# Earlier issue of three weight loads, wider update operands and new stage orders in an eight-core decoder trunk

## The diff under test

Three parts. The fourth output weight moves from slot 3 to slot 8 and, with the first half of the gate weight, from head 7 to head 6; the gate's second half moves from `w1` to `w0` of head 7, and the projection weight from slot 6 at `w0` to slot 3 at `w1` (first pass, HGRN2 layers). The operands of the update matmul `su`, which were 16 partitions high, become 128 high, with zeros in the added partitions, written in head 0 of each HGRN2 layer of the second pass. Both HEAD strings are new.

```diff
--- before.py
+++ after.py
@@ -215,12 +215,12 @@
 
 
 HEAD = (
-    "qq0+ vz4 ktr1 ve4 att0 am0 ra0 tp1- vz5 rb0 rs0 ra1 re0 ve5 qf0+ rs1 vz6 qs0+ att1 "
-     "rb1 am1 ra2 qr0+ re1 vz7 ve6 ve7 qq1+ rs2 qt0+ qf1+ ra3 tl0 rs3 vz0+ rb2 vz1+ qk0+ "
-     "qs1+ re2 ve0+ tp0 ve1+ vz2+ qr1+ rb3 qt1+ w0 re3 ve2+ vz3+ ve3+ tl1 ktr0+ w1 qk1+",
+    "qq0+ vz4 ve4 ktr1 att0 am0 tp1- ra0 rs0 vz5 rb0 re0 att1 ra1 ve5 qf0+ rs1 vz6 qs0+ "
+     "qr0+ am1 rb1 ra2 re1 ve6 vz7 ve7 rs2 qq1+ qt0+ qf1+ ra3 vz0+ rs3 rb2 vz1+ qk0+ qs1+ "
+     "ve0+ re2 tl0 tp0 vz2+ ve1+ qr1+ rb3 qt1+ re3 ve2+ w0 vz3+ w1 tl1 ve3+ qk1+ ktr0+",
     "vz4 sprep att0 ve4 tp1- am0 ra0 w0 rs0 ktr1 qq0+ vz5 rb0 su0 re0 ve5 qf0+ su1 qs0+ "
-     "ra1 so qq1+ rs1 att1 qr0+ rb1 ra2 su2 sb+ am1 vz6 re1 tl0 ve6 rs2 qf1+ qt0+ su3 vz7 "
-     "w1 rb2 ra3 qk0+ vz0+ ve7 rs3 ve0+ su4 qs1+ vz1+ re2 ve1+ tp0 su5 qr1+ ktr0+ su6 rb3 "
+     "ra1 rs1 att1 so qq1+ qr0+ rb1 ra2 su2 sb+ am1 vz6 re1 tl0 ve6 rs2 qf1+ qt0+ su3 vz7 "
+     "w1 rb2 ra3 qk0+ vz0+ ve7 rs3 ve0+ su4 qs1+ vz1+ re2 ve1+ tp0 su5 ktr0+ qr1+ su6 rb3 "
      "re3 sfin q2+ vz2+ su7 vz3+ ve2+ ve3+ qt1+ vz8+ ve8+ tl1 w2 qk1+",
 )
 WHOLE = ("sb", "sprep", "q2", "so", "sfin")
@@ -228,7 +228,9 @@
 
 def wo_slot(i, p, a, b):
 
-    return (1, 3, 8, 4)[2 * a + b] if p == 1 and i % 2 == 0 else 2 * a + b
+    if i % 2 == 1:
+        return 2 * a + b
+    return ((0, 1, 2, 8), (1, 3, 8, 4))[p][2 * a + b]
 
 
 def loads(i, p, h, word):
@@ -247,12 +249,13 @@
     if p == 0:
         if word == "w0" and 2 <= h <= 4:
             yield wo[(h - 2) // 2][h % 2]
+        if word == "w1" and h == 6:
+            yield wo[1][1]
+            yield "w", (("wg", i, p, 0), 4)
         if word == "w0" and h == 7:
-            yield wo[1][1]
-            yield "w", (("wp", i, p), 6)
-            yield "w", (("wg", i, p, 0), 4)
+            yield "w", (("wg", i, p, 1), 5)
         if word == "w1" and h == 7:
-            yield "w", (("wg", i, p, 1), 5)
+            yield "w", (("wp", i, p), 3)
     elif h == 6 and word == "w2":
         yield wo[0][0]
         yield wo[1][1]
@@ -467,7 +470,7 @@
             Sb = sa("Sb", [128, NSB, 256], BF16)
             ssq = sa("ssq", [128, 2, 9])
             rr = sa("rr", [128, 9])
-            vs = sa("vs", [16, 256], BF16)
+            vs = sa("vs", [128, 256], BF16)
             szs = sa("szs", [16, 256], BF16)
             ogs = sa("ogs", [16, 256], BF16)
             osb = sa("osb", [16, 256])
@@ -486,7 +489,7 @@
             snb = sa("snb", [128, 16, 256], BF16)
             og = sa("og", [128, 8, 256], BF16)
             kT = sa("kT", [128, 8, 128], BF16)
-        Am = C45[0:16, :].bitcast(BF16).rearrange("p (a c) -> p a c", c=128)
+        Am = C45[:, :].bitcast(BF16).rearrange("p (a c) -> p a c", c=128)
         with ExitStack() as eb:
             def sbb(name, shape, dt=F32):
                 room[0] += int(np.prod(shape[1:])) * (4 if dt == F32 else 2)
@@ -1129,7 +1132,7 @@
                     if SMP[c] > 1:
                         act.wait_ge(s_r, R[("su",) + sample_before(c) + (7,)])
                         done(("so",) + sample_before(c))
-                    nc.scalar.copy(out=vs[:, :], in_=ring[slot(key)][0:16, 0:256]).then_inc(s_va, 1)
+                    nc.scalar.copy(out=vs[0:32, :], in_=ring[slot(key)][0:32, 0:256]).then_inc(s_va, 1)
                 elif v_by_act(p, lt):
                     act.wait_ge(s_r, R[key])
                     if before(c) is not None:
@@ -1445,6 +1448,10 @@
                 pp = ring[slot(key)]
                 dve.wait_ge(s_r, R[key])
                 dve.wait_ge(s_amk, SMP[c] - 1)
+                if h == 0:
+                    nc.vector.memset(vs[32:64, :], 0.0)
+                    nc.vector.memset(vs[64:128, :], 0.0)
+                    nc.vector.memset(Am, 0.0)
                 cp(out=kkST[:, :], in_=pp[0:16, 0:128])
                 if SMP[c] > 1:
                     done(("so",) + sample_before(c))
@@ -1469,7 +1476,7 @@
                 done(("sprep",) + c)
                 if SMP[c] > 1:
                     dve.wait_ge(s_og, OG[sample_before(c) + (8,)])
-                stt(out=osb[:, :], in0=vs[:, :], scalar=qks[:, 0:1], in1=ring[slot(key)][0:16, 0:256], op0=ALU.mult, op1=ALU.add).then_inc(s_e[slot(key)], 1)
+                stt(out=osb[:, :], in0=vs[0:16, :], scalar=qks[:, 0:1], in1=ring[slot(key)][0:16, 0:256], op0=ALU.mult, op1=ALU.add).then_inc(s_e[slot(key)], 1)
 
             def sfin(i, p, h):
                 c = (i, p, h)
@@ -1662,7 +1669,7 @@
                     pool.wait_ge(d_so[t], stored(i, t))
                 if kind == "wbv" and p == 1 and t == 0:
                     pool.wait_ge(d_so[5], stored(i - 1, 5))
-                if kind == "wo" and t == 3:
+                if kind in ("wo", "wp") and t == 3:
                     if i % 2 == 0:
                         pool.wait_ge(s_qt, QB[i, p, 7, 0])
                         pool.wait_ge(s_kk, QB[i, p, 7, 0])
@@ -1732,7 +1739,7 @@
                 pool.wait_ge(*free(("sprep",) + c))
                 if SMP[c] > 1:
                     pool.wait_ge(s_r, R[("su",) + sample_before(c) + (7,)])
-                tt(out=Am, in0=kkST[:, :].unsqueeze(1).to_broadcast([16, 16, 128]), in1=csb[0:16, C_ID:C_ID + 16].unsqueeze(2).to_broadcast([16, 16, 128]), op=ALU.mult).then_inc(s_amk, 1)
+                tt(out=Am[0:16], in0=kkST[:, :].unsqueeze(1).to_broadcast([16, 16, 128]), in1=csb[0:16, C_ID:C_ID + 16].unsqueeze(2).to_broadcast([16, 16, 128]), op=ALU.mult).then_inc(s_amk, 1)
 
             def tl(i, p, h, q):
                 c = (i, p, h)
```

## What the kernel has to compute

```python
def hgrn2_mixer(h, s0, w_in, lb, g_norm, w_out):
    proj = h @ w_in
    q, f, i, z = jnp.split(proj, [D_MODEL, 2 * D_MODEL, 2 * D_MODEL + D_INNER], axis=-1)
    ...
    o, S = hgrn2_chunkwise(q, k, v, logf, s0)     # samples: S = f * S + k v^T, o = q S
    o = rmsnorm(o, g_norm).reshape(B, L, D_INNER).astype(h.dtype)
    return (o * jax.nn.silu(z)) @ w_out, S

for i in range(DEPTH):
    hn = rmsnorm(h, norm_mix[i])
    ...                                           # y, S = hgrn2_mixer(...) in even layers
    h = h + y
    gate = jax.nn.sigmoid(rmsnorm(h, norm_ple[i]) @ w_ple_gate[i])
    h = h + gate * (p[i] @ w_ple_proj[i])
```

## Baseline

| | before |
|---|---|
| time, median of 3 runs | 2813.81 us |
| profiled execution, time | 2831.17 us |
| its span on the slowest core | 2830.1 us |
| TensorE matmul busy | 2563.8 us (91%) |
| VectorE busy | 1747.7 us (62%) |
| ScalarE busy | 1342.8 us (47%) |
| GpSimd busy | 650.7 us (23%) |
| mean granted clock, cores 0 to 3 / 4 to 7 | 0.974 / 0.963 |

### Profiler output for the unedited kernel

One profiled execution on the slowest core, in us unless ns is written; L12 is line 12 of the kernel. 1 busy time (PEld: TensorE's weight loads), 2 busy tenths in 40 slices (PEclk: granted clock), 3 DMA queues, 4 the chain that ended last, 5 costly groups with the idle time before them and its releaser, 6 DMA issues.

```text
span 2830.1 us, 48478 instructions; the slowest of 8 cores (2775.7 to 2830.1 us)
## 1 busy us (share of the span) xinstructions
PE 2563.8 (91%) x14956; PEld 1254.0 (44%) x15234; DVE 1747.7 (62%) x2855; ACT 1342.8 (47%) x3159; POOL 650.7 (23%) x890
## 2 busy tenths in 40 slices
PE   4999899998998899997899899979989998999887
PEld 2444344444454444443444444434534444544443
DVE  3666345755776455755788744566468886446654
ACT  4666255324676365335555535622345554373223
POOL 1334110001344110012344421000224444200002
PEclk9889899999999999998999999999999999999999
DMA  6583451821584252734677724275057776045621
GB/s 134 79 128 63 75 92 37 144 49 23 109 141 74 52 105 49 130 95 133 164 196 189 237 70 87 50 122 111 1 123 185 193 208 209 11 94 96 115 61 46
DMA packets 61705, 302.89 MB, mean 107 GB/s; under 512 B 7056, under 2 KB 13456, under 8 KB 37520
## 3 DMA queue, kind: packets, MB, share of 16 engines
q0 software_dynamic: 31552, 188.79, 37.9%
q1 hardware_dynamic: 29904, 110.98, 11.5%
HBM read 427.38 MB, written 61.15 MB: 173 GB/s over the span
## 4 chain that ended last, share of the span: by engine, by line
PE 68%; DVE 11%; issue 8%; DMA 6%; ACT 5%; POOL 1%; DVEq 0%; ACTq 0%; SPq 0%; POOLq 0%; another core or an unknown queue 0%
PE pR L1017 14%; PE pR L830 12%; PE pR L931 12%; PE pR L1005 7%; PE pR L802 7%; PE pR L955 7%; DMA w<-lnraw 2%; DMA w<-WG 2%; PE pTr L786 2%; PE pP L969 1%; DVE C L1348 1%; PE pP L860 1%; DVE htok L1293 1%; DVE w L1462 1%; PE pO L877 1%
## 5 line engine op out<-in xcount | busy, mean ns | idle before, releaser
L830 PE MATMUL pR<-w,hn 128*128 128x512 bf16 (+1 forms) x2112 | 521.8, 392 | 13.5 <-DMA w<-WAVZ 7.9
L1017 PE MATMUL pR<-hn,w 128*128 128x512 bf16 x1993 | 462.1, 384 | 38.9 <-DVE C L1586 36.0
L931 PE MATMUL pR<-w,gT 128*128 128x512 bf16 x1989 | 470.1, 387 | 10.0 <-DMA w<-WO 4.5
L1066 ACT ACTIVATE junk<-hx 128x1024 bf16<-128x1024 f32 x144 | 152.2, 1057 | 426.3 <-DVE hx L1484 250.3
L830 PEld LDWEIGHTS pR<-w,hn 128*128 128x128 bf16 (+1 forms) x2176 | 205.2, 100 | 258.1 <-issue 85.1
L1017 PEld LDWEIGHTS pR<-hn,w 128*128 128x128 bf16 x2048 | 195.8, 99 | 258.1 <-issue 48.9
L931 PEld LDWEIGHTS pR<-w,gT 128*128 128x128 bf16 x2048 | 200.8, 100 | 242.4 <-issue 25.9
L1293 DVE SCALAR_TENSOR_TENSOR htok<-hx,rsn,C 128x1024 bf16<-128x1024 f32 x120 | 154.0, 1283 | 247.7 <-POOL rsn L1695 247.7
L802 PE MATMUL pR<-hn,w 128*128 128x512 bf16 x978 | 249.6, 401 | 16.5 <-ACT hn L1071 7.8
L955 PE MATMUL pR<-w,hn 128*128 128x512 bf16 x1000 | 238.6, 390 | 14.7 <-DMA w<-WG 11.2
L1005 PE MATMUL pR<-w,hn 128*128 128x512 bf16 (+1 forms) x1062 | 237.1, 379 | 5.1 <-DMA w<-WBV 3.4
(11 more groups left out here) (202 smaller groups left out, 4053.7 us busy)
## 6 DMA issues: line engine op xcount, KB each, us to landing
w<-WAVZ POOLq DMA_DIRECT2D x32, 1024.0 KB, 11.7
w<-WBUZ POOLq DMA_DIRECT2D x32, 1024.0 KB, 10.3
w<-st_in SPq DMA_DIRECT2D x28, 1024.0 KB, 8.8
ss_out<-w SPq DMA_DIRECT2D x28, 1024.0 KB, 4.9
w<-WO POOLq DMA_DIRECT2D x24, 1024.0 KB, 13.9
w<-WAQF POOLq DMA_DIRECT2D x32, 512.0 KB, 6.6
w<-WBV POOLq DMA_DIRECT2D x16, 1024.0 KB, 12.7
snb<-st_in POOLq DMA_DIRECT2D x32, 512.0 KB, 7.1
```

The lines of the kernel that those rows point to most:

```text
L830: ins = mm(pp[0:M, :], lhsT=hn[:, kt, lt * 128:lt * 128 + M], rhs=w[:, kt, :], start=(kt == 0), stop=(kt == 7))
L931: ins = mm(pp[:, :], lhsT=gT[:, a, 128 * lt:128 * lt + 128], rhs=w[:, a % 8, :], start=(a == 0), stop=(a == 15))
L1017: ins = mm(pp[:, :], lhsT=w[:, kt, off:off + 128], rhs=hn[:, kt, 512 * b:512 * b + 512], start=(kt == 0), stop=(kt == 7))
L1066: fn(out=junk[:, :], in_=hx[:, lt, :], func=AF.Square, scale=1.0 / 32.0, accum_out=ssn[:, n % 16:n % 16 + 1]).then_inc(s_sq, 1)
```

## Timing with the edit

Run time went down by 1.3%.

| | before | after |
|---|---|---|
| median | 2813.59 us | 2782.59 us |
| ratio, 95% interval | | 0.9866 (0.9825 to 0.9907) |
| profiled execution, time | 2831.17 us | 2781.69 us |
| its span on the slowest core | 2830.1 us | 2780.6 us |

A forecast was written before the change was run, and what follows sets the result against it. TensorE was taken to set the time, as the largest share of the chain of waits. The terms, 14 + 6 - 3 - 3 + 4, gave 18 us of gain: 2796 us, range 2775 to 2815.

The forecast's parts named there:

- Weights a head earlier: End of the first pass's last head, both HGRN2 layers: earlier weight loads save 14 us of TensorE waits, 6 us of low clock.
- GpSimd stalls behind the load into slot 3: Projection weight holds slot 3 until the last gate product, stalling GpSimd before the next layer's tile 6 rstd: 3 us lost.
- 128 partitions gain nothing and cost 3 us: Update matmuls: 128 partitions take 279 ns against 273, clock already 1.00, no gain; two sets of VectorE memsets cost about 3 us.
- The new orders give 4 us of some 35 of idle time: Second pass's heads, where TensorE idles 14.5 of 200 us: small swaps in the orders gain 4 us of some 35.
- The way to a slower time: GpSimd's stall and new order delay a head's or boundary's transposes beyond the weights' saving, some 10 us net: 2824 us.

## Afterwards

### Why the time fell in the predicted range, and which terms were wrong

The time was forecast at 2796 us and measured at 2782.59: 18 us of gain against 31. The main cause of the outcome is twofold. The weight loads issued earlier took 12.4 and 10.9 us out of the two boundaries (output projection and gate) behind the first pass's HGRN2 heads, 6.1 us of which came back in the gMLP mixers behind them. And the second pass's heads lost 7.9 and 6.5 us: moving one stage forward in their order, alone, took 11.9 us off them, and the operands' height is worth 2.7 us beside the new order (the changed kernel against the same with 64 partitions). The four terms measured, 23.3, -6.1, 2.7 and 12.0 us, add up to 31.9. The parts were measured in these stages; the time of the whole kernel moves by more than the smaller of them between executions.

- **Weights a head earlier (20 us forecast: 14 us of waits and 6 of clock).** Right, a little low. The boundaries gained 23.3 us. On the slowest core the first gate weight was issued 0.8 us ahead of the first output product before, and 23.7 us ahead of it after. The waits for output and gate weights, 15.7 us, are gone, and the time that TensorE spent at the lower clock in these two stages fell from 11.9 us each to 3.8 and 2.3. At half the full speed (1.2 against 2.4 GHz) that is worth about 9 us by this estimate; the gain without the waits leaves 7.6. With the loads alone moved, the boundaries gained 23.0 us.
- **GpSimd stalls behind the load into slot 3, ahead of the next layer's rstd (3 us forecast, an estimate without a row behind it).** The mechanism was right, the size half of it: 6.1 us. GpSimd idled 14.3 us ahead of that load's issue with the rstd behind it. The mixers grew from 179.9 and 179.8 us to 183.0 and 182.8, and with that load issued behind the last gate product's place they took 180.2 each. The clock was left out of the term: time at the lower clock in these mixers rose from 2.2 to about 4.9 us each, and with the load issued later it was 1.1 and 1.4. The first two terms missed in opposite senses, so their sum, 17 forecast and 17.2 measured, hides both misses.
- **128 partitions gain nothing and cost 3 us.** Wrong. The step compared durations, 279 ns against 273, and these do not hold the cost: it lies between the starts. Going from a matmul that uses all 128 partitions to one of 16, or back, costs TensorE 0.08 to 0.10 us more at most of the 248 changes of a trace, some 21 us in all. Where the neighbour is a product of 512 columns, the weight load at the change starts 4 ns ahead of its own matmul (median), and with equal heights 107 or 214 ns ahead, while the matmul before it runs. The Trainium skill, "TensorEngine Tiling (Array Packing)", section "Key Properties", says that changing the tiling mode drains TensorE. Its section "Available Configurations" lists modes of 128, 64 and 32 rows. The trace is in line with it, as operands of 64 partitions pause as those of 16 do (0.202 us and 0.200 us to the next product's start, 0.109 with 128); that the pause is this drain, no run here shows. Yet most of it was no gain in time. With the height alone changed, TensorE's busy time in layer 0's heads fell by 10.5 us, the stage by 3.1: the middle heads kept their 36.5 us from one update preparation to the next, and TensorE waited for VectorE's gated output, 6.7 us where it was 1.7. The height was worth 5 us in the heads alone and 2.7 us beside the new order. The memsets take VectorE 2.3 us a layer in the changed kernel, but with the height alone changed the head that holds them took 41.7 us where it took 41.9: the 3 us were no cost in time.
- **The new orders give 4 us of some 35 of idle time.** Mis-sized: with the orders alone changed the second pass's heads lost 12.0 us (315.5 to 308.9 and 302.9 to 297.5). TensorE's idle time in these heads was 37.7 and 28.7 us before (median of the cores), not 35 in all. The step called the swaps small and did not ask which wait each piece ends. The state update `rs1` ahead of the samples' output `so` and the next head's activation, alone, gave as much: TensorE's wait for the state's bf16 copy fell from 6.4 to 0.5 us in layer 0, and the last head gained 2.2 us. The earlier score product beside it added nothing to be seen (308.9 and 297.5 with it, 309.0 and 297.5 without). Not all of it reached the time: the boundaries behind these heads took 114.8 and 114.7 us with the orders alone, where before they took 111.6 and 113.6, and 113.6 each in the changed kernel.
- **The way to a slower time (2824 us)** did not happen. Of the delays that it names, the stall of GpSimd came to 6.1 us and the first pass's heads of layer 2 grew by 1.7 us; the boundaries' 23.3 us outdid both.

That the time lies 13 us from the forecast and in the range owes something to luck, as the first two misses cancel; the rest is the height, 5.7 us off, and the orders, 8 us off.

Left open: what paces the middle head at 36.0 us once the copy is in time, and why the boundaries behind the second pass's heads vary by 3 us. TensorE's wait for VectorE's `khat` stayed at 14 us in every kernel whose waits were read; no run acted on it.

### What to carry to other kernels

An order of stages is judged by which producer ends each wait, and a stage of an engine with few waits of its own can still be what the other engine waits for: moving one small state update forward took 11.9 us off the second pass's heads, and saving some 21 us of TensorE's issue time took 5 us off them, as the rest mostly turned into waits for VectorE. The cost of matmuls of few partitions is read from start to start, since durations of matmuls do not show it, and padding with zeros to the height of the neighbours took it away here. A load whose slot comes free late should be issued behind the small work that shares its engine's order; here moving that one line was worth 5.4 us in the two mixers behind it.

### What the runs showed of the hardware

- **The pause at a change of height.** 0.200 us against 0.109 from an update matmul of 256 columns to the next product, 0.312 against 0.216 into it from a product of 512 columns, at the full clock, nearly the same for 16 and 64 partitions (0.202 and 0.312). Into it from an output product it is 0.26 us at any height. The weight load takes 91 ns at 16 partitions, 93 at 64 and 98 at 128; at 16 and 64 it starts 4 ns ahead of its own matmul behind a product of 512 columns, at 128 it starts 214 ns ahead into an update and 107 ns ahead out of it.
- **A third level of the clock, in these profiles in the first layer only.** In the trace of before, core 0 and then core 4, from 20 to 200 us:

```profile
20.00:200.00 180.00, 160.95 (x907) 80.93 (x907) 125.44 (x193) 112.43 (x293) 64.53 (x85) 0.95 0.70 114
```

```profile
20.00:200.00 180.00, 159.33 (x792) 79.15 (x809) 107.19 (x174) 100.71 (x261) 57.23 (x74) 0.83 0.65 103
```

Core 4 is as busy, at a mean of 0.83, and gets through 809 weight loads for core 0's 907. The clock records put it at 0.81 from 72 to 233 us, neither 1.2 nor 2.4 GHz. Over the eight profiled kernels 34 of 64 cores had that stretch, and their first layer's heads took 283.9 us (median) against 264.2 on the others; it was sometimes four cores of a die, sometimes two, and on none in the profiled execution after. The Trainium skill, "TensorE: Matmul & The Clock Gate", Part 1, tells of a limiter that takes a whole die to 13/16 of the clock and holds it while the load lasts. The level agrees; here it also came on two cores of a die alone, and it ended after 159 to 162 us with the heads still running.
